# Earlier ones products for groups 2 to 4 of the first norm, all its additions on DVE, and fewer unread products

### What does this kernel compute?

```python
def rms_norm(x, g):
    xf = x.astype(jnp.float32)
    y = xf * lax.rsqrt(jnp.mean(xf * xf, axis=-1, keepdims=True) + EPS)
    return (y * g.astype(jnp.float32)).astype(x.dtype)
...
h = rms_norm(x, norm_0)
z = h @ w_in_0  # (B, S, MIX0_IN)
a_u, a_v, a_gate, b_x, b_gate = jnp.split(
    z, [A_WIDTH, 2 * A_WIDTH, 3 * A_WIDTH, 3 * A_WIDTH + B_WIDTH], axis=-1)
ya = spatial_gating_mixer(a_u, a_v, a_spatial_w_0, a_spatial_b_0, a_v_norm_0) * jax.nn.silu(a_gate)
yb = multiscale_pool_mixer(b_x, b_group_w_0, b_scale_0) * jax.nn.silu(b_gate)
x = x + jnp.concatenate([ya, yb], axis=-1) @ w_out_0
```

### Which lines change?

The ones products and the ScalarE passes of groups 2 to 4 are placed earlier: for group 2 after gate (1, 3), for groups 3 and 4 after gate (j - 1, 2). All additions of squares are on DVE, and those of group 0 become one chain. The unread products go from 24 and 14 to 20, 6 and 6. The gate weights 5 to 7 are loaded after the third quarter of group 2's tokens instead of the first.

```diff
-    RING = {1: 0, 2: 1, 3: 2, 5: 3, 6: 4, 7: 0}
+    RING = {1: 0, 2: 1, 3: 2, 4: 1, 5: 3, 6: 4, 7: 0}
...
-        dst, dk = (SA[j % 2], f'sa{j % 2}') if kc == 0 else (SB, 'sb') if kc == 4 else (SQ[RING[kc]], f'sq{RING[kc]}')
+        dst, dk = (SA[j % 2], f'sa{j % 2}') if kc == 0 else (SB, 'sb') if kc == 4 and j else (SQ[RING[kc]], f'sq{RING[kc]}')
...
-        a, ak = (SB, 'sb') if kc == 5 or j > 2 and kc > 5 else (SA[j % 2], f'sa{j % 2}')
-        b, bk = (SB, 'sb') if kc == 4 else (SQ[RING[kc]], f'sq{RING[kc]}')
-        S.tt('pool' if j > 2 and kc < 4 else 'dve', a[:, 0:n], a[:, 0:n], b[:, 0:n], ALU.add, [ak, bk], [ak])
+        a, ak = (SB, 'sb') if j and kc == 5 else (SA[j % 2], f'sa{j % 2}')
+        b, bk = (SB, 'sb') if kc == 4 and j else (SQ[RING[kc]], f'sq{RING[kc]}')
+        S.tt('dve', a[:, 0:n], a[:, 0:n], b[:, 0:n], ALU.add, [ak, bk], [ak])
...
-        ops = (((0, 1), ()), ((2, 3), (1,)), ((4, 5), (2,)), ((6, 7), (5, 3, 4, 6, 7) if j < 3 else (3, 5, 6, 7, 4)))[part]
+        ops = (((0, 1), ()), ((2, 3), (1,)), ((4, 5), (2,)), ((6, 7), (5, 3, 4, 6, 7)))[part]
...
-    put(0, 0, lambda: warm(24))
-    put(0, 1, lambda: warm(14), lambda: n_col(1), lambda: n_rs(1), *hs(1, *range(8)), lambda: load_x(2, 'wbg1'),
-        lambda: w_rest(range(5, 8), 'xs2_0'))
+    put(0, 0, lambda: warm(20))
+    put(0, 1, lambda: warm(6), lambda: n_col(1), lambda: n_rs(1), *hs(1, *range(8)), lambda: load_x(2, 'wbg1'),
+        lambda: w_rest(range(5, 8), 'xs2_2'))
+    put(0, 3, lambda: warm(6))
...
-    put(1, 4, lambda: n_col(2), lambda: load_x(4, 'xs0_1'), small_loads)
-    put(0, 5, lambda: n_rs(2), *hs(2, *range(8)))
+    put(1, 3, lambda: n_col(2), lambda: n_rs(2), *hs(2, *range(8)), lambda: load_x(4, 'xs0_1'), small_loads)
...
-        put(j - 1, 6 - j, lambda j=j: n_col(j))
-        put(j - 1, 7 - j, lambda j=j: n_rs(j), *hs(j, *range(8)))
+        put(j - 1, 2, lambda j=j: n_col(j), lambda j=j: n_rs(j), *hs(j, *range(8)))
```

More of the change, by code:

```diff
@@ L464, in build @@
         put(4, 2 * m + 1, lambda m=m: load_wv(m))
+    n_sq(0, 0)
     for kc in range(1, 8):
-        if kc == 1:
-            n_sq(0, 0)
         n_sq(0, kc)
[L470 to L473, removed]
+        n_add(0, kc)
     n_col(0)
```

### Where does the old version spend its time?

One profiled execution on the slowest core, in us unless ns is written; L12 is line 12 of the kernel. 1 busy time (PEld: TensorE's weight loads), 2 busy tenths in 40 slices (PEclk: granted clock), 3 DMA queues, 4 the chain that ended last, 5 costly groups with the idle time before them and its releaser, 6 DMA issues.

```text
span 761.0 us, 13499 instructions; the slowest of 8 cores (757.0 to 761.0 us)
## 1 busy us (share of the span) xinstructions
PE 720.7 (95%) x4202; PEld 348.0 (46%) x4280; DVE 448.2 (59%) x704; ACT 388.0 (51%) x672; POOL 182.3 (24%) x277
## 2 busy tenths in 40 slices
PE   1898999999999999999999999999999999999994
PEld 1543554444445555555444444444444444444442
DVE  4656328999952555555232123257677777777765
ACT  4576545657776333333121111176766677666773
POOL 1032011111622434433222111221211212112121
PEclk9899999999999999999999999999999999999999
DMA  8969164000000444503787261253344334333332
GB/s 203 224 201 146 21 102 74 0 1 1 0 1 1 84 84 84 99 14 111 217 264 127 57 111 32 48 115 59 80 87 88 73 102 91 87 88 74 101 74 84
DMA packets 73445, 66.79 MB, mean 88 GB/s; under 512 B 59424, under 2 KB 59936, under 8 KB 73376
## 3 DMA queue, kind: packets, MB, share of 16 engines
q1 hardware_dynamic: 66144, 43.02, 21.9%
q0 software_dynamic: 7232, 22.91, 17.5%
HBM read 66.41 MB, written 8.39 MB: 98 GB/s over the span
## 4 chain that ended last, share of the span: by engine, by line
PE 90%; DVE 4%; issue 3%; ACT 1%; DMA 1%; POOL 0%; DVEq 0%; SPq 0%; POOLq 0%; ACTq 0%
PE ps L151 90%; DVE HT L177 3%; DMA X<-xb 1%; ACT RS L157 1%; DVE ORAW L166 0%; DVE PTG L166 0%; POOL ST L173 0%; DVE OB L166 0%; DVE SA L166 0%; ACT JUNK L157 0%; ACT YB L157 0%; ACT VB L157 0%; DVEq L140 0%; ACT PTG L157 0%; DVE SG L177 0%
## 5 line engine op out<-in xcount | busy, mean ns | idle before, releaser
L151 PE MATMUL ps<-HT,WUG 128*128 128x512 bf16 (+1 forms) x624 | 129.3, 357 | 0.8
L157 ACT ACTIVATE PTG<-ps 128x1024 bf16<-128x1024 f32 x96 | 96.6, 1023 | 2.1 <-PE ps L151 2.0
L151 PEld LDWEIGHTS ps<-HT,WUG 128*128 128x128 bf16 x640 | 61.0, 98 | 54.4
L151 PE MATMUL ps<-HT,WBG 128*128 128x512 bf16 (+1 forms) x313 | 70.5, 377 | 11.2 <-DVE HT L177 10.6
L166 DVE TENSOR_TENSOR X<-ps,X 128x512 f32<-128x512 f32 x38 | 26.0, 691 | 88.9 <-PE ps L151 72.8
L157 ACT ACTIVATE JUNK<-X 128x1024 bf16<-128x1024 f32 (+1 forms) x20 | 20.3, 1014 | 104.8 <-DVE X L166 104.7
L151 PE MATMUL ps<-WO0A,YA 128*128 128x512 bf16 x283 | 67.1, 379 | 0.3
L151 PE MATMUL ps<-WO0B,YB 128*128 128x512 bf16 x282 | 67.1, 379 | 0.3
L166 POOL TENSOR_TENSOR M<-M,UC 128x512 f32<-128x512 f32 (+1 forms) x40 | 46.3, 1156 | 81.7 <-DVE M L177 66.9
L173 POOL TENSOR_SCALAR ST<-ST 128x1 f32<-128x1 f32 x53 | 18.6, 351 | 194.9 <-ACT JUNK L157 193.5
L151 PE MATMUL ps<-HT,WP 128*128 128x512 bf16 (+1 forms) x314 | 63.7, 359 | 0.3
(11 more groups left out here) (112 smaller groups left out, 1075.6 us busy)
## 6 DMA issues: line engine op xcount, KB each, us to landing
X<-xp SPq DMA_DIRECT2D x18, 512.0 KB, 9.0
XS<-xa SPq DMA_DIRECT2D x16, 512.0 KB, 9.1
out<-OB SPq DMA_DIRECT2D x15, 512.0 KB, 2.6
WUG<-wug POOLq DMA_DIRECT2D x8, 512.0 KB, 7.2
WBG<-wbg POOLq DMA_DIRECT2D x8, 256.0 KB, 8.1
WXT<-wxt POOLq DMA_DIRECT2D x4, 512.0 KB, 14.9
WV<-wv POOLq DMA_DIRECT2D x4, 512.0 KB, 5.3
WO0A<-wo POOLq DMA_DIRECT2D x4, 512.0 KB, 9.8
```

The lines of the kernel that those rows point to most:

```text
L151: self.op('pe', lambda e: e.matmul(out, lhsT, rhs, start=start, stop=stop), reads, writes, signal)
L157: self.op('act', lambda e: e.activation(out=out, in_=in_, func=func, **kw), reads, writes)
```

### What were the times without the change?

| what | value |
|---|---|
| time, median of 3 runs | 763.44 us (762.14 to 763.99) |
| profiled execution: its own time | 762.54 us |
| its span on the slowest core (6) | 761.0 us (cores: 757.0 to 761.0) |
| TensorE busy | 720.7 us, 95% of the span |
| share of TensorE in the chain that ended last | 90% |
| DVE, ScalarE, GpSimd busy | 448.2, 388.0, 182.3 us |
| TensorE waiting for HT of the first norm | 10.6 us, 8 waits |
| TensorE waiting for SA | 11.1 us, 1 wait |

### What was expected?

TensorE was taken to bound the kernel, its chain running over it for 90%. Terms 1.3 + 1.0 + 4.4 = 6.7 us, about 6.3 reaching the end, gave 757.1 us, range 754.5 to 760.0 us.

### Faster or slower?

Run time went down by 0.77%.

The kernel after took 757.32 us (median), the kernel before 763.65 us in the same comparison: 6.3 us less by the medians. The ratio is 0.9923, 95% interval 0.9902 to 0.9944, which is 5.9 us. The medians are over all executions, of which some fall into a slower state whatever the kernel, and the ratios leave those out. The profiled execution took 756.61 us, its slowest core (5) a span of 755.0 us.

The account below looks back on a forecast made before the run.

Parts of the forecast that it names:

- main cause: First stage: TensorE waits for HT at the start of groups 1, 2 and 3; losses there, 6.7 us, should come back nearly whole.
- Group 1's ones product, freed from the unread products ahead of it: Start of group 1: with twelve unread products fewer ahead, it starts as soon as the sum is there, about 1.3 us.
- The six that were moved: Unread products moved to ahead of group 1's first gate: they fill a wait; no gain or loss was put on them.
- Groups 2 and 3: Group 2's 1.0 us wait for its last HT slice goes; group 3's 4.4 us of HT waits and half clock go.
- Two causes: Group 3: HT took 8.43 us beside GpSimd's additions; additions on DVE and a start a gate earlier should finish HT in time.
- adverse route of the forecast: Groups 3 and 4: DVE's seven additions bring sums late; two 4.4 us stalls make about 2 us loss, 765.5 us; slower 0.03.
- low clock after group 1's start: TensorE after group 1's start: the low clock may stay; no gain was counted for it.

### Why was the prediction right, and which terms balanced?

The forecast was 757.1 us, from a sum of 6.7 us of which 6.3 should reach the end; measured were 757.3 us, and 6.3 us by the medians or 5.9 us by the ratio. The main cause is as forecast, and one part of the change alone shows it: with nothing but the ones products and ScalarE passes placed earlier, the kernel took 758.65 us against 763.36 us (4.6 us by the ratio), and the stretch that holds the starts of groups 2 and 3, from the end of gate (1, 3) to group 4's ones product, shrank from 34.8 to 30.2 us in the mean of the cores. HT of these groups is now written before TensorE, which bounds the kernel and works in order, asks for it. Whatever TensorE no longer stands in this first stage is missing from the end: from group 4's ones product on, both kernels take 684 us.

In the mean of the eight cores the gain lies in that stretch: 3.95 us there, 0.90 us from the first gate to group 1's ones product and 0.60 us between the two, together 5.45 of the 5.6 us by which the mean span fell.

Point by point, on the slowest cores of the two profiles:

- **Group 1's ones product, freed from the unread products ahead of it: 1.3 us forecast, 1.0 us measured** (from the first gate 7.33 to 6.32 us; 0.9 us in the mean). The forecast let it start as soon as the sum was there. That came true on four cores, where it waited 0.2 to 0.6 us for the sum; on the other four, the slowest among them, it still stood behind six unread products, 0.5 to 1.6 us after the sum (22.81 and 23.33 us on the slowest core). The six that were moved were to fill a wait. They did, but they also took a PSUM buffer and so kept group 1's first product 1.0 us from a slice of HT that was ready, without cost to the gate's end. With the unread products changed alone the 1.0 us appeared in the trace and not in the time (762.97 us), because the slowest core lost more in group 3's waits, where its clock fell.
- **Groups 2 and 3: 1.0 + 4.4 = 5.4 us forecast, 5.6 us there to be had** (35.84 us on the slowest core before, 30.24 us as the floor that the earlier places reach on every core). This term was read from the core that was slowest before; on six of the other seven the clock had not fallen in group 3, and it was worth 4.3 us there.
- **Two causes were given for group 3, GpSimd's additions beside HT and the late place; to mend either one removes the waits for HT.** With the additions on DVE alone HT fell from 8.43 to 5.39 us, but TensorE then stood 1.7 us for the sum of group 4, and the kernel took 760.2 us. That is the adverse route of the forecast, seven additions on DVE bringing a sum late; it came with the old places, as one stall of 1.7 us where the forecast had priced two of 4.4 us, and not with the new, where DVE is free earlier: there the sum of group 4 was ready 1.1 us before its ones product on every core. With the earlier places alone GpSimd's additions met only the end of HT (6.40 us) and cost TensorE nothing. So moving the additions is not needed for this gain. The Trainium skill, page "SBUF — State Buffer", section "Who interferes with whom", says that a DVE instruction with two SBUF inputs contends with a GpSimd instruction that reads SBUF; the traces agree, with 8.43 us beside the additions and 5.39 us without.
- **The low clock after group 1's start "may stay": it was gone on half of the cores.** On the slowest core after, the granted clock from 26 to 40 us was 1.00 (2.4 GHz), where it had been 0.76 on the slowest core before, and this stretch took 14.46 instead of 16.65 us: 2.2 us that the sum did not hold. Without the six unread products ahead of group 1's first gate, seven of eight cores had 0.88 there; the kernel took 758.0 us, which is not clear of 757.3 us, so their effect is shown on the clock and not in the time. Why they hold the clock on some cores only stays open.
- **Not in the sum: the later load of gate weights 5 to 7, which took 3.1 us back** on the slowest core after (33.32 against 30.24 us), 0.6 us in the mean of the cores. TensorE stood for these weights on three of the eight cores. Loaded as early as before, with the rest of the change kept, no core waited for them; the time, 756.9 us, is too close to 757.3 us to count as faster. The weights are issued by GpSimd and the tokens by SyncE, and from 34 to 46 us they filled DMA to a share of 0.95 to 1.06. The Trainium skill, page "DMA: Bandwidth & Descriptors", section "Issuing engines are not separate DMA queues", says that transfers issued by different engines run on the same 16 engines and interleave; the trace agrees: a weight and a quarter of the tokens land in turn, and these three weights took 10.7 to 16.1 us from issue to landing, where they took 5.7 to 8.8 us before.

So the forecast came out for its main reason, and its closeness owes something to chance: 1.0 + 5.6 + 2.2 - 3.1 = 5.7 us on the slowest cores, where 6.7 us were summed. The two terms that were missed, a clock that recovered and weights that came late, had opposite signs.

### What carries over to other kernels?

When an engine that works in order waits for a result, look first at how early the chain to it can be started: here its place in the queues alone gave three quarters of the gain, and the faster producer gave less, since it brought the next sum late. A load that is put off until another has landed can leave the DMA engines empty and then collide with what follows; look at the DMA share in short stretches, not over the span. Of eight cores the slowest makes the time, so a gain on the mean core (1.0 us in group 1, with the unread products changed alone) can stay unseen until the waits in which single cores lose their clock are gone.

### What did the runs show of the hardware?

TensorE's granted clock fell to 0.50 without a long standstill. In group 1 of the kernel before it fell after one wait of 0.87 us and products that came one by one, 0.66 us apart, while DVE wrote HT; in group 3 after two waits of 1.30 us. The same program on the same chip did so on some cores and not on others: before, from 66 to 78 us, two of eight cores had a mean clock of 0.86 and six had 1.00, with the same waits. Six unread products ahead of such a stretch, about 0.6 us of work and then a wait of about 1 us, went with a held clock on 13 of 24 cores, against 1 of 32 without them.

GpSimd's additions slowed DVE, and DVE slowed them: a slice of HT took 0.74 to 0.75 us alone and 1.75 to 1.77 us beside an addition, and an addition took 1.27 us alone (with the places alone changed) and 1.47 to 1.89 us beside a slice of HT.
